# Rotated heads of a retention layer: two PSUM banks by parity, transposes in pairs, and an order of VectorE and DMA work to match

### Which function is being tuned?

```python
def hybrid_layer(x, w_in, w_out, w_ff1, w_ff2, ln1_g, ln1_b, ln2_g, ln2_b, b_forget, ret_gn_g, gamma):
    proj = jnp.einsum('bsd,dc->bsc', x, w_in)
    fq, fk, fv, f_logit, rq, rk, rv, rg = jnp.split(proj, SPLITS, axis=-1)
    log_f = jax.nn.log_sigmoid((f_logit + b_forget).astype(jnp.float32))
    fox_out = fox_attention(fq.reshape(fshape), fk.reshape(fshape), fv.reshape(fshape), log_f)   # 8 heads of 64
    q_r = rotary(rq.reshape(rshape))                                   # 4 heads of 128
    k_r = rotary(rk.reshape(rshape)) * (RET_HEAD_DIM ** -0.5)
    ret = retention_chunkwise(q_r, k_r, rv.reshape(rshape), gamma)
    ret = head_groupnorm(ret, ret_gn_g).reshape(b, s, RET_WIDTH)
    mixed = jnp.concatenate([fox_out, jax.nn.silu(rg) * ret], axis=-1)
    x = layernorm(DEEPNORM_ALPHA * x + jnp.einsum('bsc,cd->bsd', mixed, w_out), ln1_g, ln1_b)
    hid = jnp.square(jax.nn.relu(jnp.einsum('bsd,df->bsf', x, w_ff1)))
    return layernorm(DEEPNORM_ALPHA * x + jnp.einsum('bsf,fd->bsd', hid, w_ff2), ln2_g, ln2_b)
```

### What was edited?

`rotated(u)` becomes bank 0 or 1 of `aps`, by the parity of `u`, in place of bank 2 (bank 3 for the last). TensorE transposes tiles 0 and 1 together behind half 7, and 2 and 3 behind half 11; before, tiles 0, 1 and 2 came behind halves 7, 9 and 11, and 3 also behind 11. The transposes wait for VectorE's masked copy of the scores (`fx_l`); the scores of pair 2 wait for the copy-out of tile 1 (`rt_c`); the transposes of probabilities no longer wait for `rt_c`. VectorE's order within a half changes: `fox_out` first, then the mask and maximum, the split of a weight half, a rotation (in halves 5, 6, 9, 10), and the scaling of probabilities (in the same half as its maximum, before in the next). SyncE issues the load of half 18 behind the wait for the retention's values (`rn_o`) and the load of the layer norm's rows, before ahead of both.

```diff
@@ -223,7 +223,7 @@
 
         def rotated(u):
 
-            return aps[:, 3 if u == 3 else 2, :]
+            return aps[:, u % 2, :]
 
         def blocks(cols):
 
@@ -292,10 +292,9 @@
                 sp.wait_ge(s["fx_l"], 4 * ly + 4)
                 sp.dma_start(gn_row, rows3[ly:ly + 1, :].to_broadcast([P, 4 * P])).then_inc(s["gn_row_loaded"], 16)
                 load_pair(8)
-                load(h0, LFFN, w2[ly * HALVES2 + LFFN])
                 sp.wait_ge(s["rn_o"], 2 * ly + 2)
                 load_rows(0)
-                load(h0, LFFN + 1, w2[ly * HALVES2 + LFFN + 1])
+                load_pair(9)
                 sp.wait_ge(s["gn_lo"], 2 * ly + 2)
                 load_rows(1)
                 if ly + 1 < LAYERS:
@@ -697,10 +696,9 @@
                         fox_out((l - 7) // 2)
                     if 6 <= l <= 12 and l % 2 == 0:
                         fox_copy((l - 6) // 2)
-                    if l in (7, 9, 11):
+                    if l in (7, 11):
                         rotated_out((l - 7) // 2)
-                    if l == 11:
-                        rotated_out(3)
+                        rotated_out((l - 7) // 2 + 1)
                     if l <= LRV:
                         split(g0, p + l + 4)
                     if 4 <= l <= 10 and l % 2 == 0:
@@ -1257,24 +1255,22 @@
                         fox_decays()
                     if l == LFQ:
                         fox_decays_lo()
+                    if 7 <= l <= 13 and l % 2:
+                        fox_out((l - 7) // 2)
                     if 4 <= l <= 10 and l % 2 == 0:
                         fox_max((l - 4) // 2)
-                    if 5 <= l <= 11 and l % 2:
-                        fox_scale((l - 5) // 2)
-                    if 7 <= l <= 13 and l % 2:
-                        fox_out((l - 7) // 2)
-                    if l in (5, 7, 9):
-                        rotate((l - 5) // 2)
-                    if l == LRG + 1:
-                        gated(0)
-                        gated(1)
                     if l == 12:
                         for h in range(RET_HEADS):
                             retention_mask(h)
                     if l <= LRV:
                         split(g0, p + l + 4)
-                    if l == 10:
-                        rotate(3)
+                    if l in (5, 6, 9, 10):
+                        rotate(l - 5 if l < 8 else l - 7)
+                    if 4 <= l <= 10 and l % 2 == 0:
+                        fox_scale((l - 4) // 2)
+                    if l == LRG + 1:
+                        gated(0)
+                        gated(1)
                     if l == 12:
                         dve.wait_ge(s["gn_row_loaded"], 16 * (ly + 1))
                         scaled_gate(0)
@@ -1659,6 +1655,8 @@
                 def fox_scores(c):
                     if c >= 1:
                         pe.wait_ge(s["fx_l"], ly * 4 + c)
+                    if c == 2:
+                        pe.wait_ge(s["rt_c"], ly * 4 + 2)
                     for hh in range(2):
                         q, k = (b[64 * hh:64 * hh + 64, c, :] for b in (fq, fk))
                         pe.matmul(aps[:, hh, 0:128], q[:, 0:128], k[:, 0:128], start=True, stop=False,
@@ -1680,7 +1678,6 @@
                     pe.wait_ge(s["fx_p"], ly * 4 + c + 1)
                     if c >= 1:
                         pe.wait_ge(s["fx_pt"], ly * 4 + c)
-                        pe.wait_ge(s["rt_c"], ly * 4 + (c if c < 3 else 4))
                     for hh in range(2):
                         for j in range(3):
                             ins = pe.transpose(aps[:, 2 + hh, j * P:(j + 1) * P],
@@ -1808,10 +1805,10 @@
                         pe.wait_ge(s["rn_m"], ly * 2 + 2)
                     if 7 <= l <= 13 and l % 2:
                         fox_values((l - 7) // 2)
-                    if l in (7, 9, 11):
+                    if l in (7, 11):
+                        pe.wait_ge(s["fx_l"], ly * 4 + (l - 3) // 2)
                         turn_rotated((l - 7) // 2)
-                    if l == 11:
-                        turn_rotated(3)
+                        turn_rotated((l - 7) // 2 + 1)
                     if l == 12:
                         pe.wait_ge(s["rt_c"], ly * 4 + 4)
                         retention_scores(0)
```

### What does the profiler show before the change?

The page is one execution under the profiler, slowest core; times in us unless marked ns, Lnnn a source line. Parts: engine busy times, 40 slices in busy tenths (PEclk is TensorE's granted clock), DMA queues, the critical chain, the costliest instruction groups (busy, mean ns, idle before and its releaser), DMA issues.

```text
span 1249.4 us, 18093 instructions
## 1 busy us (share of the span) xinstructions
PE 1220.0 (98%) x7392; PEld 1072.4 (86%) x7392; DVE 770.5 (62%) x859; ACT 612.1 (49%) x685; POOL 0.2 (0%) x4
## 2 busy tenths in 40 slices
PE   5999999999999999999999999999999999999997
PEld 4979999888888888989888888998988888899995
DVE  5566785575465575555447777555476777755555
ACT  4555554556444454443355645444445554544441
POOL 0000000000000000000000000000000000000000
PEclk9989999999999999999999999999999999999999
DMA  5653344454465536555445454655545345465550
GB/s 205 226 188 136 135 138 165 141 191 142 175 241 174 198 133 210 197 171 199 168 139 199 143 204 147 224 172 198 195 141 202 135 146 199 169 212 192 185 185 34
DMA packets 32956, 217.17 MB, mean 174 GB/s; under 512 B 3840, under 2 KB 5888, under 8 KB 7296
## 3 DMA queue, kind: packets, MB, share of 16 engines
q1 hardware_dynamic: 32896, 216.31, 49.1%
HBM read 215.24 MB, written 1.05 MB: 173 GB/s over the span
## 4 chain that ended last, share of the span: by engine, by line
PE 86%; DVE 7%; DMA 3%; ACT 2%; issue 2%; SPq 0%; DVEq 0%; ACTq 0%
PE gps L1341 30%; PE gps L1380 9%; PE gps L1388 8%; PE gps L1381 8%; PE aps L1380 7%; PE aps L1381 7%; PE aps L1388 7%; DMA raw<-w 3%; DVE w_lo L748 2%; ACT w_hi L331 1%; PE aps L1503 1%; PE aps L1406 1%; DVE rs L895 1%; DVE B L905 1%; DVE B L846 1%
## 5 line engine op out<-in xcount | busy, mean ns | idle before, releaser
L748 DVE TENSOR_TENSOR w_lo<-raw,w_hi 128x2048 fp32r<-128x2048 f32 x196 | 448.7, 2290 | 268.1 <-ACT w_hi L331 267.5
L331 ACT ACTIVATE w_hi<-raw 128x2048 fp32r<-128x2048 f32 x196 | 374.4, 1911 | 207.1 <-PE aps L1388 98.8
L1341 PE MATMUL gps<-R_hi,w_hi 128*128 128x256 f32 x736 | 192.5, 283 | 0.0
L1341 PE MATMUL gps<-R_hi,w_lo 128*128 128x256 f32 x736 | 192.3, 283 | 0.0
L1380 PE MATMUL aps<-w_hi,Q_hi 128*128 128x512 f32 x416 | 162.2, 390 | 0.5 <-DVE Q_lo L1121 0.5
L1381 PE MATMUL aps<-w_lo,Q_hi 128*128 128x512 f32 x416 | 162.2, 390 | 0.0
L1341 PE MATMUL gps<-R_lo,w_hi 128*128 128x256 f32 x736 | 147.6, 283 | 0.0
L1341 PE MATMUL gps<-H_hi,w_hi 128*128 128x256 f32 x512 | 136.3, 288 | 5.9 <-ACT H_hi L366 5.7
L1341 PEld LDWEIGHTS gps<-R_hi,w_lo 128*128 128x128 f32 x736 | 141.2, 192 | 0.8
L1341 PEld LDWEIGHTS gps<-R_hi,w_hi 128*128 128x128 f32 x736 | 141.1, 192 | 0.8
L1341 PE MATMUL gps<-H_hi,w_lo 128*128 128x256 f32 x512 | 134.4, 284 | 0.0
(11 more groups left out here) (215 smaller groups left out, 1489.8 us busy)
## 6 DMA issues: line engine op xcount, KB each, us to landing
raw<-w SPq DMA_DIRECT2D x196, 1024.0 KB, 4.8
B<-rows SPq DMA_DIRECT2D x4, 1024.0 KB, 4.6
B<-x_t SPq DMA_DIRECT2D x2, 512.0 KB, 4.6
B<-mem_t SPq DMA_DIRECT2D x1, 1024.0 KB, 9.1
B<-x SPq DMA_DIRECT2D x1, 1024.0 KB, 7.3
out<-B SPq DMA_DIRECT2D x4, 256.0 KB, 2.0
B<-con SPq DMA_DIRECT2D x1, 896.0 KB, 8.4
B<-rows SPq DMA_DIRECT2D x1, 512.0 KB, 6.5
```

Of the source, the lines that this page charges most:

```text
L331: act.activation(w_hi[:, ring(l), :], raw[:, raw_slot(l), :], ACT.Copy)\
L748: dve.tensor_tensor(w_lo[:, ring(l), :], raw[:, raw_slot(l), :], w_hi[:, ring(l), :].bitcast(F32), ALU.subtract)\
L1341: return pe.matmul(gps[:, bank_, nt * T:(nt + 1) * T], w[:, r, c:c + P], op[:, k, :], start=start, stop=stop, skip_group_check=True)
```

### How long did it take before?

| quantity | value |
|---|---|
| time, median of 3 runs | 1249.69 us (1248.09 to 1251.18) |
| time of the profiled execution | 1251.18 us |
| its span | 1249.4 us |
| TensorE matmuls busy | 1220.0 us, 98% of the span |
| VectorE busy | 770.5 us, 62% |
| ScalarE busy | 612.1 us, 49% |
| granted TensorE clock, mean | 0.996 |

### What did the forecast say?

The prediction took TensorE to bound the kernel where the change acts; 1249.7 us, plus 1.6 for the late load, minus 0.2 for the transposes, gave 1251.1 us. It predicted 1251.0 us, between 1248.2 and 1254.0 us.

### Faster or slower?

New time over old: 1.0064, so slower.

The changed kernel takes 1257.93 us (median; 1256.24 to 1258.70), against 1249.67 us for the kernel before (1248.09 to 1251.18). The ratio is 1.0064, with a 95% interval of 1.0047 to 1.0082: slower by 8.3 us, outside the predicted range.

A forecast was written before the change was run, and what follows sets the result against it.

The forecast's parts named there:

- the new order on VectorE and ScalarE lies off the path: End of a projection and output projection: rearranging rotation, scaling and split was expected to bring no gain and no cost.
- No wait to shorten: In the 70 us where the change acts, TensorE's matmuls are busy for 69.77 us, so no wait could be shortened.
- The late load: Half 18 lands behind the norm's rows, ScalarE rounds it 2.1 us later, TensorE waits 0.8 us per layer, 1.6 in all.
- The 0.2 us that the pairing of transposes might save: TensorE, between weight halves: one group of transposes fewer was expected to save perhaps 0.2 us.
- The banks and pairs: New banks for the rotated tiles and transposes in pairs: no gain expected, since no matmul or transpose is removed.
- The way to the other side: Both layers wait 2.1 us, the norm's chain doubles it: 8.4 us lost, 1258 us; slower by over 0.3% had chance 0.14.

### Why was the prediction wrong?

**The main cause.** The change moved VectorE's two gate products from ahead of the split of a weight half to behind it, and TensorE waits for the first of them before it may overwrite its PSUM bank. It waited 2.7 us in each of the two layers, 5.4 us in all, where it had not waited at all; behind the wait its clock fell in one or both layers of the profiled executions, which cost a further 1.3 to 1.6 us each time. With the products alone put back the changed kernel took 1250.54 us instead of 1257.93 us. With the products alone moved, the kernel before took 1256.49 us, against 1249.94 us for its own runs beside it.

**The step that failed: that the new order on VectorE and ScalarE lies off the path.** The prediction named rotation, scaling, split and banks, found no wait of TensorE to be shortened, and took the order to be free. It did not look at the gate products, which the same hunk of the diff moves and which the description of the change leaves out as well. No wait to shorten was right; it does not mean that no wait can arise. In the kernel before, the products began at 708.38 us and took 0.68 us each, and TensorE came to the bank of the first at 710.51 us: a slack of about 1.4 us. The change put 1.97 us of VectorE waiting for ScalarE and a split of 2.29 us ahead of them. Both durations could have been had from the trace before, where the split ran from 710.44 us, also behind a wait on ScalarE: products behind it begin at about 710.44 + 2.29 = 712.7 us, the first is done some 0.7 us later, and TensorE would have waited about 2.9 us, estimated from these rows alone. It waited 2.7 us.

**Why VectorE did not do the product while it was idle.** It was free from 705.35 to 707.33 us, with the sigmoid done at 704.09 us, and still did the split first. The trace shows it keeping program order even when the later instruction was ready. The Trainium skill says the same on the page "PSUM — Partial Sum Buffer", section "Engine vs sequencer instructions": the queues of VectorE and ScalarE are strictly first in, first out. The trace agrees with it, by those 1.97 us of idle time.

**The late load: right mechanism, size too large.** The prediction let the load of half 18 (the first weights of the feed-forward part), queued behind the norm's rows, delay ScalarE's rounding of that half to 735.2 us; it was 735.34 us. From there it expected waits of 0.8 us a layer, 1.6 us in all. The waits came to 0.57 us in the first layer and 0.28 us in the second, 0.85 us; in the trace the load costs 0.79 and 0.10 us between like instructions. With this load alone put back those waits were gone, but the time, 1257.63 us, was too close to 1257.93 us to show it. The 0.2 us that the pairing of transposes might save does not show either.

**The banks and pairs: right.** With the gate products and the load both put back, so that only banks, pairs and the order of rotation, split and scaling were new, the kernel took 1250.19 us, a ratio of 1.0004 (0.9994 to 1.0013), and TensorE was busy for 69.77 of 70 us at the end of the projection, as before.

**The way to the other side.** The 8.4 us that it named is close to the measured 8.3 us by chance: that was to come from the load and the norm's chain, and the load's waits were 0.85 us.

**What the sum leaves open.** From the gate's sigmoid to the scaling of the normed retention a layer takes 24.18 us in the kernel before. With the late gate products it takes 3.0 us more where the clock stays and 4.3 to 4.7 us more where it falls, in six layers of three kernels. Two layers and 0.9 us for the load make 6.9 to 10.3 us; 8.3 us was measured, and 8.4 us was lost in the one execution that the trace shows. How often the clock falls in executions without a profile is not shown. So it also stays open why the whole change without the late load took 1257.63 us and the gate products moved alone 1256.49 us: TensorE waits 2.7 us a layer in both, and their runs overlap (1256.81 to 1258.86 and 1255.57 to 1258.62 us).

### What carries over to other kernels?

When a diff reorders an engine that has much idle time, list each instruction that moves, the one that waits for it, and the slack between them; an idle share of 38% said nothing about a product with 1.4 us of slack. In a program run in order, work that frees a bank for the bounding engine goes ahead of prefetch work that may itself wait for a third engine: the weight half split here was not needed until three halves later. And "the bounding engine waits nowhere here" bounds what a change can win, not what it can lose.

### What did the runs show of the hardware?

The same wait of 2.7 us did not always cost the same. In the three traces with the late gate products there are six such waits. The two in the kernel with only the products moved were followed by a granted clock of 0.66 over the next 12 matmuls, which took 4.16 and 4.17 us; in the changed kernel the one of the first layer kept the full clock (2.87 us) and the one of the second had 0.64 (4.28 us); in the kernel with only the load put back it was 1.00 (2.85 us) and 0.62 (4.45 us). The length of the wait does not decide it alone: in the first block a wait of 2.84 us kept the full clock (the kernel with only the gate products put back), and one of 2.41 us was followed by matmuls of 0.63 us instead of 0.40 us (the kernel with both put back). The Trainium skill, page "TensorE: Matmul & The Clock Gate", section "Part 1: The HAM clock gate (the "warmup" mystery)", describes a gate that passes half the clock's pulses unless recent activity releases it; the traces agree that the clock fell behind a pause, and show that a pause of this length was followed by a fall in some cases and not in others. A stall of 2.7 us so cost about half as much again (1.3 to 1.6 us) in four of the six cases.
